# Token halves at every sublayer end and beginning, four slots of split weights, and layers written out, in a two-layer decoder trunk

### What is the reference?

```python
def rms_norm(x, g):
    xf = x.astype(jnp.float32)
    y = xf * lax.rsqrt(jnp.mean(xf * xf, axis=-1, keepdims=True) + RMS_EPS)
    return (y * g.astype(jnp.float32)).astype(x.dtype)

def swiglu(x, wg, wu, wd):
    return (jax.nn.silu(x @ wg) * (x @ wu)) @ wd
...
for l in range(DEPTH):
    ...
    h = h + 0.5 * rms_norm(swiglu(rms_norm(h, nr[0]), p['ffn_gate'][0], p['ffn_up'][0], p['ffn_down'][0]), nr[1])
    m, st = token_mix(rms_norm(h, nr[2]), pos0, None if past_fn is None else past_fn(l), p)
    h = h + rms_norm(m, nr[3])
    h = h + 0.5 * rms_norm(swiglu(rms_norm(h, nr[4]), p['ffn_gate'][1], p['ffn_up'][1], p['ffn_down'][1]), nr[5])
```

### What was edited?

1. **Layers written out.** The loop over the layers and `boundary` are gone. Semaphores are never cleared; counts go on from layer to layer. The norm weights of both layers are loaded once at the start (`vn`), and the constants in two parts.
2. **Norm scale at the products' eviction.** The split of `hT` no longer waits for the norm factor: `xnH` and `xnL` are the parts of `hT * gain`. The factor (`rstd`) multiplies the products when they leave PSUM: in the FFN in two DVE operations per chunk (on the gate product before Silu, on the up product in PSUM), in the projection in the eviction, which moves from ACT to DVE. The projection's taps are now five after each unit from the sixth on.
3. **Ends and beginnings by token halves.** The last two units of a sublayer run first for tokens 0 to 259, then for 260 to 519 (`pe_out_end`). The first three units of the next do the same (`pe_entry`), with the sums of squares of the new `hT` between their products. DVE does the end and the beginning in one pass per half (`dve_entry`). The running sum of squares moves from POOL to DVE. At the mixer's end six of the eight `merged` tiles and the first two `w_out` units are split during the last norms.
4. **Four slots of split weights.** `wL` now overlies `nat`, so a slot holds one unit from its load until PE has finished it; SP waits for `unit_done` of the unit four before, and ACT for the load alone.

```diff
-    wH = over("wH", at_w, 4 * UK * P, [P, 2, UK, P], F32R)
-    wL = over("wL", at_w, 6 * UK * P, [P, 2, UK, P], F32R)
+    wL = over("wL", at_w, 0, [P, 4, UK, P], F32R)
+    wH = over("wH", at_w, 4 * UK * P, [P, 4, UK, P], F32R)
...
-        with sp.Fori(0, DEPTH) as l:
-            boundary(sp, l, T)
+        for l in layers(T):
...
+    def pe_out_end(pe, e, units, xh, xl):
+        for h in range(2):
+            for i, (u, m, k0, nk) in enumerate(units):
+                ends = m == KC - 2 or i == 1
+                if h == 0:
+                    pe.wait_ge(S("lo_ready"), count(u + 1, None))
+                    if k0 == 0:
+                        pe.wait_ge(S("f_out"), tiles_before(e) + m - 1)
+                        pe.wait_ge(S("fq_ready"), tiles_before(e) + m - 1)
+                for k in range(nk):
+                    ins = pe_products(pe, u, k, 2 * (m % 2), h, xh, xl, k0 + k, k0 + k == 0, ends and k == nk - 1)
+                if h:
+                    ins.then_inc(S("unit_done"), 1)
+                elif ends:
+                    ins.then_inc(S("f_half"), 1)
+                if h and i == 0:
+                    pe_out_sums(pe, e, 0)
+        pe_out_sums(pe, e, 1)
+    def pe_out_sums(pe, e, h):
+        n = KC - full(e)
+        pe.wait_ge(S("sq_added"), adds_before(e) + full(e) - 1)
+        pe.matmul(ps[:, 6 + h, 0:HALF], ones, rstd[:, half(h)], start=True, stop=False)
+        for i in range(n):
+            pe.wait_ge(S("fq_ready"), tiles_before(e) + full(e) + h * n + i + 1)
+            ins = pe.matmul(ps[:, 6 + h, 0:HALF], ones, sq[:, (full(e) + i) % 2, half(h)], start=False,
+                            stop=i == n - 1)
+        ins.then_inc(S("fs_done"), 1)
+    def pe_entry(pe, e, u0):
+        for h in range(2):
+            for k in range(KC):
+                pe.wait_ge(S("xl_ready"), 16 * e + 8 * h + k + 1)
+                for i in range(2 + h):
+                    if h == 0 and k == 0:
+                        pe.wait_ge(S("lo_ready"), count(u0 + i + 1, None))
+                    ins = pe_products(pe, u0 + i, k, 2 * i, h, xnH, xnL, k, k == 0, k == KC - 1)
+                    if h and k == KC - 1:
+                        ins.then_inc(S("unit_done"), 1)
+                if k:
+                    pe_h_sums(pe, e, h, k - 1)
+            pe_h_sums(pe, e, h, KC - 1)
+            if h == 0:
+                pe.wait_ge(S("lo_ready"), count(u0 + 3, None))
+                for k in range(KC):
+                    pe_products(pe, u0 + 2, k, 4, h, xnH, xnL, k, k == 0, k == KC - 1)
+        pe.wait_ge(S("hroot"), 2 * e + 2)
+        pe_unit(pe, u0 + 3, 6, xnH, xnL)
...
+    def act_out_half(act, e, h):
+        n = KC - full(e)
+        for i in range(n):
+            m = full(e) + i
+            if h == 0:
+                act.wait_ge(S("f_half"), firsts_before(e) + i + 1)
+            else:
+                act.wait_ge(S("unit_done"), U_END * ((e - 1) // 3) + END_UNITS[(e - 1) % 3] - n + i + 1)
+            act.wait_ge(S("sq_added"), adds_before(e) + m - 2)
+            act.activation(f_v[:, m, half(h)], ps[:, 2 * (m % 2) + h, 0:HALF], ACT.Copy).then_inc(S("f_out"), 1)
+            act.activation(sq[:, m % 2, half(h)], ps[:, 2 * (m % 2) + h, 0:HALF], ACT.Square)\
+                .then_inc(S("fq_ready"), 1)
+    def act_entry(act, e, n, u0):
+        splits = {(0, 4): 2, (1, 0): 3}
+        if e == 0:
+            act.wait_ge(S("vn_ready"), 3)
+            for c in range(KC):
+                act_first(act, c)
+                if c >= KC - 2:
+                    act_unit(act, u0 + c - (KC - 2))
+        for h in range(2):
+            for k in range(KC):
+                act_h_step(act, e, n, h, k)
+                if (h, k) in splits:
+                    act_unit(act, u0 + splits[h, k])
+                if e and (h, k) == (0, 0):
+                    act_out_half(act, e, 1)
+                if e and (h, k) == (0, 1):
+                    act_out_root(act, e, 1)
+                if (h, k) == (1, 2):
+                    act_h_root(act, e, 0)
+        act_h_root(act, e, 1)
...
+    def dve_h_low(dve, e, n, h, k):
+        dve.wait_ge(S("xh_ready"), 16 * e + 8 * h + k + 1)
+        dve.scalar_tensor_tensor(out=xnL[:, k, half(h)], in0=hT[:, k, half(h)], scalar=gain(n, k),
+                                 in1=xnH[:, k, half(h)].bitcast(F32), op0=ALU.mult, op1=ALU.subtract)\
+            .then_inc(S("xl_ready"), 1)
+    def dve_entry(dve, e, post, pre, u0):
+        splits = {(0, 6): 2, (1, 3): 3}
+        if e == 0:
+            for u in range(2):
+                dve_unit(dve, u0 + u)
+        for h in range(2):
+            if e:
+                dve_recip(dve, e, "froot", h)
+            for i in range(KC + 2):
+                if e and i < KC:
+                    dve_post(dve, e, post, h, i)
+                if e and 1 <= i < KC + 1:
+                    dve_residual(dve, e, h, i - 1)
+                if i >= 2 and pre is not None:
+                    dve_h_low(dve, e, pre, h, i - 2)
+                if pre is not None and (h, i) in splits:
+                    dve_unit(dve, u0 + splits[h, i])
+        if pre is not None:
+            for h in range(2):
+                dve_recip(dve, e, "hroot", h)
...
-    def sp_unit(sp, u, src, nk=UK, j=None):
-        if u >= 4 or j is not None:
-            sp.wait_ge(S("lo_ready"), count(u - 3, j))
-            if j is not None:
-                sp.sem_inc(fence, 1)
-        sp.dma_start(nat[:, u % 4, 0:nk, :], src.rearrange("a (k p) n -> p (a k) n", p=P))\
-            .then_inc(S(f"nat_full{u % 4}"), 16)
+    def sp_slot(sp, u, j=None):
+        if u + U_END * lay[0] >= 4 or j is not None:
+            sp.wait_ge(S("unit_done"), count(u - 3, j))
+            if j is not None:
+                sp.sem_inc(fence, 1)
...
-        if u >= 2 or j is not None:
-            act.wait_ge(S("unit_done"), count(u - 1, j))
...
+    def dve_ffn(dve, f):
+        def chunk(c, j=None):
+            dve.wait_ge(S("unit_done"), count(U_UP[f] + 2 * c + 1, j))
+            dve.tensor_tensor(halves(sg[:, c, :]), pair(4 * c), halves(rstd[:, :]), ALU.mult)\
+                .then_inc(S("gr_ready"), 1)
+            if c or j is not None:
+                for n in range(2):
+                    dve_unit(dve, U_UP[f] + 2 * c + n + 2, j=j)
+            dve.wait_ge(S("unit_done"), count(U_UP[f] + 2 * c + 2, j))
+            dve.tensor_tensor(pair(4 * c + 2), pair(4 * c + 2), halves(rstd[:, :]), ALU.mult)\
+                .then_inc(S("ur_ready"), 1)
+            dve.wait_ge(S("ur_ready"), chunks(f, c + 1, j))
+            dve.wait_ge(S("sg_ready"), chunks(f, c + 1, j))
+            dve.tensor_tensor(halves(sg[:, c, :]), halves(sg[:, c, :]), pair(4 * c + 2), ALU.mult)\
+                .then_inc(S("gm_ready"), 1)
+            dve.wait_ge(S("ah_ready"), chunks(f, c + 1, j))
+            hi, lo = (v[:, c:c + 1, :] if j is None else v[:, bass.ds(j * 2 + c, 1), :] for v in (actH, actL))
+            dve.tensor_tensor(lo, sg[:, c:c + 1, :], hi.bitcast(F32), ALU.subtract).then_inc(S("gu_used"), 1)
+        for c in range(2):
+            chunk(c)
+        with dve.Fori(1, FC // 2) as j:
+            for c in range(2):
+                chunk(c, j)
...
+    def dve_project_unit(dve, c):
+        if 4 <= c + 2 < NPROJ:
+            dve_unit(dve, U_IN + c + 2)
+        dve.wait_ge(S("unit_done"), count(U_IN + c + 1, None))
+        dve.tensor_tensor(halves(proj[:, c, :]), pair(2 * c if c < 4 else 2 * (c % 2)), halves(rstd[:, :]), ALU.mult)\
+            .then_inc(S("p_used"), 1)
+    def dve_project(dve, T, link):
+        for c in range(NPROJ):
+            dve_project_unit(dve, c)
+            if c == 4:
+                dve_conv_in(dve, T, link)
+            elif 5 <= c < 18:
+                dve_conv_taps(dve, T, 5 * (c - 5), min(5 * (c - 4), 2 * CW))
+            if c == 17:
+                dve_rope(dve, T, link, 0, 2)
+                dve_conv_end(dve, T, link)
+            elif c == 19:
+                dve_conv_centre(dve, T, link)
+            elif c == 20:
+                dve_conv_scale(dve, T, link)
+        dve_conv_bias(dve, T, link)
+        dve_rope(dve, T, link, 2, 6)
...
+    def act_rw_out(act, T, link):
+        act.wait_ge(S("o_mm"), at("o_mm", 2))
+        act.wait_ge(*stage("attn_done"))
+        act_merged_hi(act, 0, 3)
+        act.wait_ge(*stage("g_centered"))
+        link(act.activation(tr, oT, ACT.Square))
+        act.sem_inc(S("gsq"), 1)
+        act_merged_hi(act, 3, 6)
+        act.wait_ge(S("gvar"), at("gvar", 1))
+        for m in range(2):
+            ins = act.activation(halves(nkk[:, m, :]), pair(2 * m), ACT.Sqrt, scale=1 / HD,
+                                 bias=cst[:, C_EPS + 2:C_EPS + 3])
+        link(ins)
+        act.sem_inc(S("groot"), 1)
+        act.wait_ge(S("wkv_st"), at("wkv_st", 64))
+        for u in OUT_UNITS[0:2]:
+            act_unit(act, u)
+        act.wait_ge(*stage("oc_ready"))
```

(5 more changed lines are left out.)

1092 lines of the change are left out of this document (539 added, 553 removed).

### What did one profiled run look like?

The page is one execution under the profiler, slowest core; times in us unless marked ns, Lnnn a source line. Parts: engine busy times, 40 slices in busy tenths (PEclk is TensorE's granted clock), DMA queues, the critical chain, the costliest instruction groups (busy, mean ns, idle before and its releaser), DMA issues.

```text
span 2956.6 us, 53551 instructions
## 1 busy us (share of the span) xinstructions
PE 2618.8 (89%) x22558; PEld 2482.6 (84%) x22558; DVE 1264.6 (43%) x1692; ACT 964.4 (33%) x1523; POOL 83.2 (3%) x72
## 2 busy tenths in 40 slices
PE   6999989978878679999779999899797796799997
PEld 5999988966658679999769999799676586799997
DVE  3333236737636453332333332465476454533323
ACT  3444223324311233442243332233433113433322
POOL 0000010000000000000000000000000000000000
PEclk9999999987879889999989999999768698899999
DMA  3333324230020213333123333331300102133331
GB/s 101 90 92 90 93 84 105 58 98 3 7 52 3 73 52 91 92 90 92 40 85 89 92 89 93 98 92 41 95 1 16 43 5 86 51 92 92 89 93 55
DMA packets 409048, 206.91 MB, mean 70 GB/s; under 512 B 51332, under 2 KB 407342, under 8 KB 408800
## 3 DMA queue, kind: packets, MB, share of 16 engines
q1 hardware_dynamic: 408880, 204.55, 24.4%
HBM read 197.86 MB, written 11.30 MB: 71 GB/s over the span
## 4 chain that ended last, share of the span: by engine, by line
PE 81%; DVE 12%; ACT 3%; issue 1%; DMA 1%; PEldq 0%; SPq 0%; ACTq 0%; DVEq 0%
PE ps L416 21%; PE ps L420 21%; PE ps L417 21%; PE ps L270 3%; PE ps L1217 3%; PE ps L1203 2%; PE ps L1101 1%; DVE rstd L328 1%; DVE sg L340 1%; PE ps L1660 1%; PE ps L1186 1%; DMA big<-in_cmp_w 1%; DVE xnL L345 1%; ACT big L1231 1%; PE ps L1415 1%
## 5 line engine op out<-in xcount | busy, mean ns | idle before, releaser
L416 PE MATMUL ps<-xnH,wH 128*128 128x260 f32 x3520 | 931.4, 285 | 46.0 <-DVE xnL L345 46.0
L417 PE MATMUL ps<-xnL,wH 128*128 128x260 f32 x3520 | 922.6, 284 | 0.0
L405 DVE TENSOR_TENSOR wL<-nat,wH 128x1024 fp32r<-128x1024 f32 (+1 forms) x332 | 398.0, 1200 | 1118.1 <-ACT wH L401 1117.2
L420 PE MATMUL ps<-xnH,wL 128*128 128x260 f32 x3520 | 712.4, 284 | 0.0
L416 PEld LDWEIGHTS ps<-xnH,wH 128*128 128x128 f32 x3520 | 668.9, 190 | 51.5 <-issue 41.4
L401 ACT ACTIVATE wH<-nat 128x1024 fp32r<-128x1024 f32 (+1 forms) x332 | 344.7, 1039 | 1078.6 <-PE ps L420 1078.6
L417 PEld LDWEIGHTS ps<-xnL,wH 128*128 128x128 f32 x3520 | 667.8, 190 | 0.2
L420 PEld LDWEIGHTS ps<-xnH,wL 128*128 128x128 f32 x3520 | 546.8, 190 | 0.0
L417 PE MATMUL ps<-actL,wH 128*128 128x260 f32 x1408 | 368.1, 283 | 0.0
L416 PE MATMUL ps<-actH,wH 128*128 128x260 f32 x1408 | 367.8, 282 | 0.0
L420 PE MATMUL ps<-actH,wL 128*128 128x260 f32 x1408 | 283.5, 282 | 0.0
(11 more groups left out here) (333 smaller groups left out, 2894.8 us busy)
## 6 DMA issues: line engine op xcount, KB each, us to landing
nat<-in_ffn_gate SPq DMA_DIRECT2D x88, 512.0 KB, 3.7
nat<-in_ffn_up SPq DMA_DIRECT2D x88, 512.0 KB, 3.7
nat<-in_ffn_down SPq DMA_DIRECT2D x64, 512.0 KB, 3.6
nat<-in_w_in SPq DMA_DIRECT2D x36, 512.0 KB, 3.7
nat<-in_ffn_down SPq DMA_DIRECT2D x32, 384.0 KB, 3.2
big<-in_cmp_w SPq DMA_DIRECT2D x8, 512.0 KB, 10.2
nat<-in_w_in SPq DMA_DIRECT2D x16, 256.0 KB, 3.1
nat<-in_w_out SPq DMA_DIRECT2D x32, 128.0 KB, 2.8
```

The source lines that it names most:

```text
L405: dve.tensor_tensor(wL[:, u % 2, 0:nk, :], nat[:, u % 4, 0:nk, :], wH[:, u % 2, 0:nk, :].bitcast(F32), ALU.subtract).then_inc(S("lo_ready" ...
L416: pe.matmul(out, wH[:, u % 2, k, :], xh[:, k0 + k, t], start=first and k == 0, stop=False)
L417: pe.matmul(out, wH[:, u % 2, k, :], xl[:, k0 + k, t], start=False, stop=False)
L420: ins = pe.matmul(out, wL[:, u % 2, k, :], xh[:, k0 + k, t], start=False, stop=last and k == nk - 1)
```

### How long did it take before?

| | us |
|---|---|
| device time, median of 3 runs | 2953.69 (2952.25 to 2957.86) |
| the profiled execution | 2958.39 |
| its span, first to last instruction | 2956.6 |
| PE busy in the span | 2618.8 |
| DVE busy | 1264.6 |
| ACT busy | 964.4 |

### What did the forecast say?

PE (89% busy) was taken to bound the kernel, through idle time and its clock. Seams 64 - 3, boundary 34.4, start 15.4, end 4, before `w_out` 16, projection -18: 112.8 saved, forecast 2841 us, range 2803 to 2885.

### Did it help?

New time over old: 0.9696, so faster.

| | before | after |
|---|---|---|
| device time, median (lowest to highest), 4 runs each | 2952.97 (2950.87 to 2957.86) | **2862.77** (2861.40 to 2868.13) |
| ratio, 95% interval | | 0.9696 (0.9678 to 0.9713) |
| the profiled execution, its span | 2958.39, 2956.6 | 2861.40, 2859.6 |
| mean granted clock of PE | 0.918 | 0.937 |
| busy DVE, ACT, POOL | 1264.6, 964.4, 83.2 | 1410.7, 847.6, 34.3 |

The change saves 90 us by the medians and 97.0 by the two spans. That is **faster**, inside the range of 2803 to 2885, but some 22 us short of the forecast by the medians and 16 by the spans.

A forecast was written before the change was run, and what follows sets the result against it.

The forecast's parts named there:

- The end: After the kernel's last product: half 1 normed while half 2 is summed, 23.3 us against 27.8, 4 gained.
- Rival C: Weight slots held from load to last product delay the loads, giving 2954 us or more; chance 0.04.
- D: Whole kernel: gains and losses cancel within 0.2% (6 us); chance 0.02.
- 24.9: Seam, first product to fourth unit: 144 half-unit products, 14 sums and 1.4, PE setting the pace, 24.9 us.
- A + 9.75: At a seam, first new product about 9.6 us after the end of the last two units for half 1.
- The clock: At each seam, PE's idle time of some 2.6 us was taken to cost 3.5 us through a lowered clock.
- A: The clock holds: short idle times cost nothing at five seams and the projection, whose waits vanish: 2805 us; chance 0.10.
- Rival B: In the seams DVE's dependent operations set the pace, 1.6 us per chunk, 31.6 instead of 24.9: 2881 us; chance 0.22.
- The start: Kernel start: first product at 23, fourth unit begun at 47.9 against 68.8; 15.4 us gained after deductions.
- The fifth unit: In each of four FFNs, copy and subtraction standing behind the first chunk's work add 1.5 us of new wait.
- Before `w_out`: Six of eight `merged` tiles split earlier, so six k-steps run in idle time: 8 us per layer, 16 gained.
- The projection: Waits of 1.6 and 3.2 us, tail longer by 7.3: 5.5 lost per layer, 3.5 for clock, 18 in all.

The follow-up runs named there:

- experiment 3: Changed kernel with the third unit moved (copy to chunk 2, subtraction behind chunk 7) and the high part issued ahead of the square: 2831.91 us.
- experiment 4: Changed kernel with each FFN's fifth-unit copy ahead of chunk 0's Silu and its subtraction behind chunk 0's second scaling: 2862.17 us.
- experiment 6: Changed kernel with the early split of `merged` undone, all eight tiles split behind the last one: 2879.32 us.
- experiments 5 and 9: 5: changed kernel, convolution centred ahead of tile 19's eviction, 2871.73 us. 9: that plus third-unit, high-part-first, fifth-unit edits, six taps per unit, convolution end before rotations, 2810.85 us.
- experiment 1: Changed kernel with the third unit's copy moved to chunk 2 and its subtraction behind the last chunk's low part: 2859.69 us.

### Why was the prediction right, and where it was off?

**Right: the shape.** The gain comes from the seams and the boundary; 3.54 us without products where 3.7 was forecast; no stretch like 1461 to 1508 is left; the FFN streams are untouched; the scalings are hidden; DVE's busy time is up by 146 us (some 130 forecast). The end gave 5.7 (4 plus 0.9). Rival C is out: with a slot held for four units, the units still take 5.75 us. D is out.

**The term that failed most: "24.9"**, the three first units from 144 products, 14 sums and 1.4. It took 30.5. The step that compares 1.3 us of DVE per chunk with 1.2 and 1.5 of PE, "so PE sets the pace, barely", is near to the engines' work (though by its own figures DVE was the slower one in half 1) and left out two waits: the two buffers of squares between PE and ACT, and the third unit's copy and subtraction, which the forecast did not place at all. At equal clock the boundary's beginning takes 30.5 us, 29.3 with the third unit moved alone (30.8 measured, 1.6 of it the fall), 27.0 with the high part first alone, 26.7 with both. So the ring is worth 3.5 us and the third unit 1.3 alone and 0.3 behind the ring. The 1.8 us that are left above 24.9 were not taken away by any run: 1.2 of them are in half 2, which takes 13.9 us where its products, sums and root were reckoned at 12.7, and where DVE's subtraction of 1.22 us stands in the chunks. The 5.6 us, at five places and in part at the start, are more than the whole shortfall; cheaper falls of the clock and the mixer gave some back. Two smaller slips of the sum: 9.3 and 0.45 put the first product at A + 9.75 and not 9.6, and the end's 27.8 - 23.3 - 0.9 is 3.6, not 4.

**The clock, over-priced.** 3.5 us per seam were taken; measured are 1.0, 2.7, 2.7 and twice nothing. A fall in a seam of the changed kernel lasts 3.41 us and not 10, and idle times of 2.5 and 2.7 us are followed by one in some seams only. The trace of the kernel before already had such a short one, in the mixer, with an idle time as long as the forecast's 2.6 (clock 0.51, then 0.99):

```profile
816.42 3.47 PE L1660 MATMUL ps<-big,cst 128*128 128x512 f32 x4 [2.62 <-DVEq L1671]
```

```profile
816.00:819.40 3.40, 2.98 (x4) 1.18 (x4) 0.61 (x3) 2.33 (x7) 0.00 (x0) 0.51 0.20 58
819.50:822.90 3.40, 0.39 (x1) 0.00 (x0) 2.90 (x3) 2.40 (x5) 0.00 (x0) 0.99 0.21 58
```

A's ground, that no fall follows an idle time this short alone, overlooks it. The truth lay between the forecast and A, nearer to A, and that was luck for the total: of the 17.5 us taken for five seams 11 were not spent, and they hid part of the first error. Rival B came out near in time at a seam (31.6 against 30.5) by the wrong mechanism; its 0.1 us for a semaphore is shown by no row. The page "VectorE: DVE Perf Modes" of the Trainium skill, section "The TRN2 errata — SBUF-src ops pay a fixed extra latency per instruction", gives for a float32 `tensor_tensor` of 260 elements 0.43 us, and the addition L473 of experiment 3 agrees with 0.42; the scaling L468 and the low part L478, which are `scalar_tensor_tensor`, take 0.48. What sets a pace, though, are the starts, and they are 0.34 to 0.40 apart.

**The start:** 10.9 to the fourth unit instead of 16.9 (15.4, and the 1.5 that comes later). The first product came at 25.5, not at 23: the input's transposes ended at 21.8, not 19, as their load was not there earlier (first transpose at 10.94, against 10.80 in the earlier trace rows). The rest is the ring, and a table load of 1.28 us on ACT ahead of the first root:

```profile
45.54 0.42 ACT L423 ACTIVATE sq<-hT 128x260 f32<-128x260 f32 x1 [4.41 <-PE ps L361]
45.98 1.28 ACT L401 ACT_TABLE_LOAD   x1
```

It stands in a chunk of 3.6 us; with the high part first it is covered (1.5 us).

**The fifth unit:** 1.2 of 1.5, but the working named one of two waits that end together (experiment 4).

**Before `w_out`:** 8 per layer forecast, 8.5 measured in layer 0 and 15.2 in layer 1. The early split itself is 4.9 of it. With the split undone (experiment 6) the wait is still 7.4 us against the 9.0 of before, and the first unit takes 7.3 against 8.2, as less of it is at half clock: 2.5 us more, of which the 1.6 of wait has no experiment. The last 1.1 lie in the 394 us of mixer ahead of it. In layer 1 some 7 are the clock inside the mixer, by which the kernel before differs from its own layer 0. What was not forecast is the 1.9 us that the rest of `w_out` lost, 0.9 of it the moved sums.

**The projection:** 8.0 of loss per layer for 9.0. Two of the three waits were as named (2.5 for 1.6, 3.2 for 3.2); the third, a tail longer by 7.3, did not show as such. Their waits in the changed kernel are these, and experiments 5 and 9 remove both:

```profile
PE ps L288 <- ACTq L1144: 6.4, 2, 3.2
...
PE ps L288 <- DVEq L1061: 5.0, 2, 2.5
```

### What carries over to other kernels?

When a chunked hand-over between engines is laid out, don't cost only each engine's work per chunk, but look for what stands behind a wait for a buffer, and issue the part that others wait for (here the high part) ahead of the part that waits (the square). A wait named in the profile is the one that ended last, and another of equal length may lie under it. Where the clock wanders in one part of a kernel, compare stretches between two instructions of the trace, not whole times, and look at the granted clock of both stretches first: in experiment 1 a fall that cost 1.6 us in one of them hid a gain of 1.3.

### What did the runs show of the hardware?

- The same program in the same stretch got different clocks. Between the projection's last product and the end of `w_out`'s first unit the kernel before took 411 us in one layer and 418 in the other, and the changed kernel 403 and 409 in layer 0 of two executions. The kernel before had its two layers at 0.76 and 0.64 for the same hundred microseconds of it.

```profile
700.00:800.00 100.00, 87.62 (x512) 68.31 (x509) 76.76 (x148) 35.53 (x123) 0.00 (x0) 0.76 0.00 1
...
2161.00:2261.00 100.00, 92.54 (x460) 72.69 (x460) 71.31 (x136) 33.25 (x117) 0.00 (x0) 0.64 0.00 1
```

- Nearly equal idle times of PE (2.5 and 2.7 us, two after the other) were followed by 3.41 us at half clock in the first seam of the changed kernel and by none in the boundary and the seam at 1834.
- DVE operations on 260 elements that do not read the result of the one before, with durations of 0.48, 0.42 and 0.48 us, start 0.40, 0.34 and 0.40 apart.
